# Softmax denominators of a dilated attention inverted on ScalarE instead of VectorE, and residue masks loaded at the end of the projections

## What was changed

The reciprocal leaves VectorE. ScalarE computes exp(-ln(den)) in two instructions, after the exponential of unit 3c+5 for column c, and once more at the end for the last column. `finish` on VectorE keeps the multiply and stands after the mask of the same unit. The transfer of mk1 no longer waits for the first PV; it waits for the last projection unit alone.

```diff
--- before.py
+++ after.py
@@ -239,7 +239,7 @@
         s_vst, s_ust, s_dst, s_pooled = [sem("s_" + n) for n in ("vst", "ust", "dst", "pooled")]
         s_trA, s_trD = sem("s_trA"), sem("s_trD")
 
-        s_S, s_exp, s_pt, s_pv, s_rd, s_fin = [sem("s_" + n) for n in ("S", "exp", "pt", "pv", "rd", "fin")]
+        s_S, s_exp, s_pt, s_pv, s_rdl, s_rd, s_fin = [sem("s_" + n) for n in ("S", "exp", "pt", "pv", "rdl", "rd", "fin")]
 
         s_nsq, s_nmm, s_rsl, s_rsd, s_nrm = [sem("s_" + n) for n in ("nsq", "nmm", "rsl", "rsd", "nrm")]
         s_op, s_h1, s_mk, s_mksq, s_mkd, s_mkl, s_mkr, s_kc = [sem("s_" + n) for n in ("op", "h1", "mk", "mksq", "mkd", "mkl", "mkr", "kc")]
@@ -776,6 +776,17 @@
                         scale_w(10 + T - 13, (0, 2))
 
 
+            def den_inverse(c):
+
+                if c == 0:
+                    act.wait_ge(s_unit, NU)
+                if c >= 2:
+                    act.wait_ge(s_fin, c - 1)
+                act.wait_ge(s_pv, 3 * c + 3)
+                act.activation(out=rdt[c % 2], in_=psb[6 + c % 2], func=AF.Ln).then_inc(s_rdl, 1)
+                act.wait_ge(s_rdl, c + 1)
+                act.activation(out=rdt[c % 2], in_=rdt[c % 2], func=AF.Exp, scale=-1.0).then_inc(s_rd, 1)
+
             for u in range(NA):
                 if u < 5:
                     slot_rest(NU + u)
@@ -786,6 +797,9 @@
                 act.wait_ge(s_S, u + 1)
                 b0 = 2 * (u % 2)
                 act.activation(out=Pt[u % 4], in_=psall[:, b0 * 512:(b0 + 2) * 512], func=AF.Exp).then_inc(s_exp, 1)
+                if u >= 5 and u % 3 == 2:
+                    den_inverse((u - 5) // 3)
+            den_inverse(15)
 
 
             def norm_sq(i, kc, src, n=512):
@@ -1078,23 +1092,19 @@
 
             def finish(c):
                 h, r4 = c // 4, c % 4
-                dve.wait_ge(s_pv, 3 * c + 3)
                 if c == 0:
                     dve.wait_ge(s_unit, NU)
-                if c == 1:
-                    dve.wait_ge(s_pmm, 16)
-                dve.reciprocal(out=rdt[c % 2], in_=psb[6 + c % 2]).then_inc(s_rd, 1)
                 dve.wait_ge(s_rd, c + 1)
                 dve.tensor_tensor(out=attnT[:, h * 2048 + r4 * 512:h * 2048 + (r4 + 1) * 512], in0=psb[4 + c % 2], in1=rdt[c % 2],
                                   op=ALU.mult).then_inc(s_fin, 1)
 
-            for u in range(NA + LAG):
+            for u in range(NA):
                 if u < 5:
                     slot_rest(NU + u)
-                if u < NA:
-                    mask(u)
-                if u >= LAG and (u - LAG) % 3 == 2:
-                    finish((u - LAG) // 3)
+                mask(u)
+                if u >= 5 and u % 3 == 2:
+                    finish((u - 5) // 3)
+            finish(15)
 
 
             def add1(n_):
@@ -1290,7 +1300,6 @@
 
 
             pool.wait_ge(s_unit, NU)
-            pool.wait_ge(s_pv, 1)
             wload(view(142 * KB, 3072, BF16), mask_d[:, 2304:5376], l_mk1)
             pool.wait_ge(s_tr, len(PAIRS))
             pool.wait_ge(s_rope, len(PAIRS))
```

## The computation

```python
for g, (window, dilation) in enumerate(DILATED_PAIRS):   # (128,1), (512,4), (2048,16)
    a, m, l = dilated_branch(q[:, :, g], k, v, window, dilation)
    accs.append(a); ms.append(m); ls.append(l)
...
num = jnp.sum(wts[..., None] * jnp.stack(accs), axis=0)
den = jnp.sum(wts * jnp.stack(ls), axis=0)
attn = (num / den[..., None]).astype(xn.dtype).reshape(B, S, KV_W)
```

## Where the time went without the edit

| what | before |
|---|---|
| median of 3 runs | 1112.1 us |
| profiled execution, its own time | 1110.79 us |
| span of the slowest core (core 3) | 1109.2 us |
| TensorE busy | 983.5 us, 89% |
| VectorE busy | 477.8 us, 43% |
| ScalarE busy | 388.7 us, 35% |
| mean granted TensorE clock, core 3 | 0.975 |
| reciprocals (16) | 53.7 us, 3357 ns each |

### Its profile

How to read it: one execution, slowest core, us unless ns; L and a number is a source line. 1 busy time by engine, 2 the same in 40 slices (tenths; PEclk the granted TensorE clock), 3 DMA queues, 4 the chain that set the end, 5 groups by cost and what they waited for, 6 DMA issues and landing times.

```text
span 1109.2 us, 17231 instructions; the slowest of 8 cores (1096.9 to 1109.2 us)
## 1 busy us (share of the span) xinstructions
PE 983.5 (89%) x5752; PEld 481.6 (43%) x5752; DVE 477.8 (43%) x951; ACT 388.7 (35%) x737; POOL 137.3 (12%) x209
## 2 busy tenths in 40 slices
PE   2798999999877776997867899999999999999998
PEld 1354444444445553443323344444444444444443
DVE  4465566666647997564224721111113311111111
ACT  3365455554454451345777311111202111111000
POOL 1263323223320001000000000001000000000000
PEclk9899999999989998998989999999999999999999
DMA  9996402000066655720020024444648244448171
GB/s 225 223 208 147 67 14 49 11 11 10 12 168 108 192 200 143 123 38 1 1 39 1 1 38 77 76 76 69 122 100 153 70 77 76 76 76 142 48 153 57
DMA packets 66004, 96.44 MB, mean 87 GB/s; under 512 B 28160, under 2 KB 39168, under 8 KB 63744
## 3 DMA queue, kind: packets, MB, share of 16 engines
q0 software_dynamic: 28624, 50.99, 28.8%
q1 hardware_dynamic: 36864, 44.20, 13.1%
q10 hardware_dynamic: 432, 0.16, 0.1%
HBM read 133.74 MB, written 12.58 MB: 132 GB/s over the span
## 4 chain that ended last, share of the span: by engine, by line
PE 67%; DVE 12%; ACT 7%; DMA 7%; issue 6%; ACTq 0%; DVEq 0%; SPq 0%; POOLq 0%
PE psall L637 14%; PE psall L617 14%; PE psall L623 14%; PE psall L341 11%; DVE arena L1086 4%; PE psall L494 4%; DMA arena<-xt 3%; DVE arena L1000 2%; DMA v_scr<-arena 2%; PE psall L593 2%; DVE arena L986 1%; PE psall L477 1%; PE psall L367 1%; DVE arena L1110 1%; DMA arena<-w_in_t 1%
## 5 line engine op out<-in xcount | busy, mean ns | idle before, releaser
L341 PE MATMUL psall<-arena 128*128 128x512 bf16 x1032 | 240.6, 383 | 16.7 <-DVE arena L1000 12.0
L617 PE MATMUL psall<-arena 128*128 128x512 bf16 x704 | 166.3, 379 | 1.1 <-DVE arena L1174 1.1
L623 PE MATMUL psall<-arena 128*128 128x512 bf16 x704 | 166.3, 379 | 0.0
L1200 DVE TENSOR_TENSOR arena<-arena,psall 128x512 bf16<-128x512 f32 x88 | 60.5, 688 | 243.3 <-PE psall L623 237.2
L637 PE MATMUL psall<-arena 128*128 128x512 bf16 x704 | 152.9, 379 | 2.0 <-DVE arena L1200 2.0
L341 PEld LDWEIGHTS psall<-arena 128*128 128x128 bf16 x1032 | 97.7, 99 | 128.2 <-issue 28.2
L909 ACT ACTIVATE arena<-psall 128x512 f32<-128x512 f32 x88 | 52.5, 597 | 243.1 <-PE psall L617 243.1
L637 PEld LDWEIGHTS psall<-arena 128*128 128x128 bf16 x704 | 68.7, 98 | 85.5 <-issue 2.9
L617 PEld LDWEIGHTS psall<-arena 128*128 128x128 bf16 x704 | 68.8, 98 | 84.3 <-issue 1.5
L623 PEld LDWEIGHTS psall<-arena 128*128 128x128 bf16 x704 | 68.9, 98 | 83.1
L1000 DVE SCALAR_TENSOR_TENSOR arena<-psall,arena 128x128 bf16<-128x128 f32 x320 | 87.1, 343 | 24.7 <-ACT arena L702 24.4
(11 more groups left out here) (115 smaller groups left out, 943.3 us busy)
## 6 DMA issues: line engine op xcount, KB each, us to landing
arena<-w_gu_t POOLq DMA_DIRECT2D x22, 1024.0 KB, 8.7
arena<-w_in_t SPq DMA_DIRECT2D x12, 1024.0 KB, 13.9
arena<-w_d_t POOLq DMA_DIRECT2D x8, 1408.0 KB, 17.5
arena<-xr SPq DMA_DIRECT2D x4, 2048.0 KB, 12.5
outT<-arena SPq DMA_DIRECT2D x32, 256.0 KB, 3.7
arena<-xt POOLq DMA_DIRECT2D x7, 1024.0 KB, 12.8
v_scr<-arena SPq DMA_DIRECT2D x32, 128.0 KB, 3.2
arena<-v_scr SPq DMA_DIRECT2D x4, 1024.0 KB, 6.5
```

The source lines that it names most:

```text
L341: ins = pe.matmul(psb[bank], lhsT=xs(T, kc), rhs=wch[c][:, kc * 512:(kc + 1) * 512], start=kc == 0, stop=kc == 7)
L617: ins = pe.matmul(psb[(2 * n) % 4], lhsT=w[:, kc * 512 + fl * 128: kc * 512 + fl * 128 + 128], rhs=hnh[:, kc * 1024 + t2 * 512: kc * 1024 ...
L623: ins = pe.matmul(psb[(2 * n + 1) % 4], lhsT=w[:, kc * 512 + 256 + fl * 128: kc * 512 + 256 + fl * 128 + 128], rhs=hnh[:, kc * 1024 + t2 * ...
L1200: dve.tensor_tensor(out=actv[f][:, t2 * 512:(t2 + 1) * 512], in0=sgb[n % 2], in1=psb[(2 * n + 1) % 4], op=ALU.mult).then_inc(s_act, 1)
```

## Measured

Run time went down by 3.2%.

| | before | after |
|---|---|---|
| first comparison, median | 1111.6 us (1110.5 to 1112.2, 4 runs) | 1075.5 us (1075.0 to 1079.0, 4 runs) |
| the same two kernels timed again | 1109.1 us (1105.1 to 1113.6, 10 runs) | 1077.8 us (1075.7 to 1083.6, 5 runs) |
| median of the eight cores' spans, second comparison | 1101.7 us | 1071.9 us |
| profiled execution, its own time and span | 1110.79, 1109.2 us (core 3) | 1079.02, 1077.5 us (core 6) |
| attention stage, median of the cores in the profile | 107.7 us | 76.8 us |

The ratio was 0.9683 (95% interval 0.9661 to 0.9706) in the first comparison and 0.9727 (0.9691 to 0.9762) in the second. The attention stage is counted here from a core's first exponential of scores to the start of its last multiply by an inverse.

A forecast was written before the change was run, and what follows sets the result against it. VectorE was taken to bound the attention stage before the change and ScalarE after it. Columns 21.6 us, start 5 us and tail about 2 us made about 29 us together, giving 1083 us, between 1077 and 1091 us.

The forecast's parts named there:

- The main cause: Attention stage, about 326 to 436 us: VectorE sets the pace, busy 5.77 of 6.00 us; the change takes 3.36 us off it.
- the start of the stage: Masks 5 to 7 ran at 343.00; mask 5 can run near 338 with its load there by then: 5 us gained.
- The column's length: Attention stage after the change: ScalarE needs 4.30 us a column, 4.5 to 4.6 us with small gaps; TensorE just below at 4.17.
- The tail: After the last column: shorter by about 2 us, 3.36 us against 1.23 us plus a handover.
- the term of the columns: From the sixth unit (mask 5) to the last, 14 columns: 14 x (6.09 - 4.55) = 21.6 us gained.
- The 29 us: Whole gain summed from columns, start and tail of the attention stage, all on the path that sets the end.
- The feared loss: TensorE's clock falls through the attention stage, 4.17 us become about 7.1, some 10 us lost, 1122 us; chance of slower 0.02.

## Review

### Why the prediction had the mechanism and missed the range

The prediction was 1083 us in a range of 1077 to 1091; the kernel took 1075.5 us, 36 us less than before, where 29 had been summed.

**The main cause was named rightly.** In the attention stage VectorE's time per column of three units set the pace: three masks, a reciprocal of 3.36 us and a multiply made 6.09 us, while TensorE was busy 4.17 of 6 us. With the inverse alone moved to ScalarE the kernel took 1082.5 us beside 1107.6, some 25 us less; with the reciprocal left on VectorE but halved it lost 20 us. With the mask load alone moved up the time did not change (ratio 0.9995; the median over the eight cores, here called the median core, fell by 1.7 us). What waited showed it too: TensorE's matmuls of the values (PV) waited 29.8 us for VectorE's masks before (core 3) and 1.4 us after (core 6).

**The early load pays only with the inverse moved.** The prediction put 5 us on the start of the stage, where mask 5, the first to need the moved load, stood behind both the first reciprocal and its load. From the first exponential to mask 5 the median core took 15.2 us before and 10.5 after, so the size was right. With the inverse moved and the load late, mask 5 waited 3.7 to 6.5 us for the load; moving the load up as well took the stage from 82.5 to 76.8 us on the median core. With the reciprocal in place the same move was worth 1.3 us of the stage. The wait of 1.65 us that the trace before showed was only what stuck out behind the reciprocal.

**The column's length came out near, its reason did not hold.** The prediction added ScalarE's single durations with the two new instructions (4.30 us), added small gaps, and had ScalarE pace the stage at 4.5 to 4.6 us a column, with TensorE just below. Over the eight cores the columns took 4.53 us on the mean and 4.47 on the median (4.37 to 4.75), which is in part luck. ScalarE itself needs less: instructions that follow each other overlap (three exponentials of 1.024 us took 2.97 us), and on core 0 it did a whole column, logarithm and exponential included, in 4.09 us without waiting for TensorE. TensorE's own work is as long: with the logarithm taken out, columns fell to 4.09 us, with TensorE busy 6.00 of 6.00 us in a stretch. So the two engines are nearly tied. The first columns on core 0 of the changed kernel took 4.09, 4.81, 4.18 and 4.47 us, and in the longest ScalarE waited 0.65 us for TensorE's scores; single columns of 5 to 7 us, some of them with gaps in TensorE's stream, made up the rest. The missing logarithm, 0.6 us a column, fits this: single columns of 5 to 8 us remained, and it took only 1.4 us off the stage, half of it in the tail behind the last column, and 4 us off the median core, not the 10 of a stage that ScalarE paces.

That logarithm and exponential can alternate at no further cost is seen in the stage: 594 and 632 ns, as in the cross-attention before. The Trainium skill, in "ScalarE: Activation LUTs", section "Table sets: the hidden batching unit", says that both lie in one set of tables, so that switching between them reloads nothing; the trace agrees, with the exponential starting about 0.1 us after the logarithm's end.

**The tail was right, the term of the columns was too small.** From the end of the last PV to the last multiply it took 3.55 us before (core 3) and 1.50 us after (core 6), 2 us less as predicted. The 14 columns of the sum were put at 14 x (6.09 - 4.55) = 21.6 us of gain and gave 24.3: from mask 5 to the last mask the median core took 86.8 us before, 6.20 a column, and 62.5 after, 4.46 a column. The 6.09 us were those of an undisturbed column; the trace before has longer ones between. With 4.7 us at the start and 2 in the tail this makes 31 us; the stage of the median core fell by 30.9 us, from 107.7 to 76.8.

**The step that failed was the one from the stage to the slowest core.** The 29 us were subtracted from 1112.1 us, the median of three runs, and the range was drawn as if only the sum were uncertain. But the time is that of the slowest of eight cores, and this scatters by itself: when the two kernels were timed again, the kernel before took 1105.1 to 1113.6 us in ten runs and the kernel after 1075.7 to 1083.6 us in five. Over these runs the median core fell by 29.8 us (1101.7 to 1071.9), about what was summed, and the slowest by 31 us (1109.1 to 1077.8). In the first comparison the median core fell by as much (1101.4 us in the profiled execution before, 1071.7 in the runs after), but the slowest core stood some 10 us above it before and 4 us after: of the 36 us about 30 are what the median core lost and 6 are this lead. So of the 7 us beyond the sum 1 to 2 are the term of the columns and the rest is the lead, for which the prediction had no term. In the profile before, core 3 started its last projection matmul at 319.6 us and the others at 312.1 to 314.7; core 3 kept that lag and ended at 1109.2 us, the others at 1103.3 at most. This lag comes ahead of all that the change touches; what makes it was not tried. The 29 us taken from the ten runs' 1109.1 us give 1080 us, 2 us over the 1077.8 of the second timing.

**The feared loss did not come.** The fear was that TensorE's granted clock would fall to its lower level through the stage. After the change it was 0.50 from 322 to 328 us on core 6, as it had been at the opening of the stage before (0.54 from 326 to 332 us on core 3), and then 1.00 in most of the stage, with TensorE busy 5.2 to 6.0 us in ten of the twelve stretches of 6 us up to 400. It fell again only for a few us behind a gap in TensorE's work (a mean of 0.63 from 355 to 359 us, between its two levels of 1.2 and 2.4 GHz).

### What to carry to other kernels

Where one engine's long instruction stands in order before short ones that others wait for, count its time per turn of the loop against the next engine's time per turn: the gain is the difference, not the whole instruction, and both engines that come next should be summed, with the overlap that a trace shows between instructions that follow each other. A wait that the trace shows as short may be covered by an instruction that is about to go; look at when its transfer lands against when the reader could run, and move both. On a program of several cores, predict the median core and add the lead of the slowest, with the scatter of that lead in the range.

### What had not been expected of the hardware

A reciprocal of 128x512 f32 on VectorE took 3,357 ns and one of 128x256 1,753 ns, about 6.3 ns per further column, while a multiply of 128x512 took 692 ns: the inverse by logarithm and exponential on ScalarE (1.23 us) is shorter in itself, not only elsewhere.

Once TensorE is nearly full, gaps appear on it that wait for nothing the profile shows; in the stage before the change the trace has none of 0.3 us or more. On core 6, the second row's seven matmuls belong to one batch of seventeen (start, us, instruction, idle before):

```profile
352.48 0.45 PE L454 MATMUL psall<-arena 128*128 128x64 bf16 x10
...
355.32 0.36 PE L454 MATMUL psall<-arena 128*128 128x64 bf16 x7 [2.39 <-issue]
...
356.79 1.01 PE L454 MATMUL psall<-arena 128*128 128x128 bf16 x8
```

On five of the eight cores the trace has one or two such gaps of 1.2 to 2.8 us in this stage. After this one the clock fell (0.63 from 355 to 359 us) and a batch that takes 0.61 us took 1.01 us. In this gap the DMA engines were full (share 1.01 in 352 to 358 us), and the queue for instructions moved one packet (352.7 to 353.7 us). The Trainium skill, in "Runtime: NRT & Kernel Launch", section "Instruction fetch mechanics", says that each engine streams its instructions in blocks over a DMA queue of its own and that this is mostly hidden; that the gap is such a fetch, late behind other transfers, fits this but was not tried. It fits the other gaps too: on these five cores a packet of 16 KB on that queue began from 1.1 us before to 0.4 us after the start of each gap of 1.2 us or more.
